# Late w_ada chunks inside the heads, the last pair's gather ahead of its down products, the last 2 MB of expert weights in two transfers, and the first tile's sum in PSUM

**Profiler page.** One profiled execution on the slowest core, in us unless ns is written; L12 is line 12 of the kernel. 1 busy time (PEld: TensorE's weight loads), 2 busy tenths in 40 slices (PEclk: granted clock), 3 DMA queues, 4 the chain that ended last, 5 costly groups with the idle time before them and its releaser, 6 DMA issues. The chain is left out here.

```text
span 1521.2 us, 19879 instructions
## 1 busy us (share of the span) xinstructions
PE 1421.0 (93%) x8029; PEld 843.9 (55%) x8029; DVE 585.2 (38%) x979; ACT 446.5 (29%) x589; POOL 39.4 (3%) x81
## 2 busy tenths in 40 slices
PE   9999999999999999988988988989889999899998
PEld 9987897344434433333323433423334788788887
DVE  4984556210210221120210210210212685777765
ACT  5654533121112112112111111111102546454343
POOL 2000030000000000000000000000000022000000
PEclk9999999999999999999999999999999999999999
DMA  8597899999999999999999999999999451646552
GB/s 285 181 291 251 283 321 378 417 428 428 428 429 428 428 430 430 428 429 428 430 429 430 428 429 429 430 429 428 430 428 342 137 184 56 205 155 194 194 189 88
DMA packets 126952, 516.60 MB, mean 340 GB/s; under 512 B 6895, under 2 KB 95312, under 8 KB 102288
## 3 DMA queue, kind: packets, MB, share of 16 engines
q1 hardware_dynamic: 126032, 513.72, 84.8%
q10 hardware_dynamic: 864, 2.10, 0.5%
HBM read 514.75 MB, written 1.05 MB: 339 GB/s over the span
## 5 line engine op out<-in xcount | busy, mean ns | idle before, releaser
L1336 PE MATMUL ps<-ring,xg 128*64 128x512 f32 x1456 | 324.8, 595 | 25.1 <-DMA ring<-in_expert_w_up 22.1
L1485 DVE TENSOR_TENSOR glu<-ps,bupT 128x512 f32<-128x512 f32 x32 | 22.1, 692 | 718.8 <-PE ps L1345 718.8
L1336 PEld LDWEIGHTS ps<-ring,xg 128*64 128x64 f32 x1456 | 102.4, 137 | 241.5 <-issue 191.4
L88 ACT ACTIVATE hrow<-ps 128x1024 f32<-128x1024 f32 x32 | 32.8, 1024 | 472.3 <-PE ps L1336 472.3
L1361 PE MATMUL ps<-ring,act 128*64 128x512 f32 x608 | 136.2, 595 | 0.0
L2238 PE MATMUL ps<-h_halves,w_hi 128*128 128x512 f32 x352 | 122.1, 392 | 0.1
L2349 DVE TENSOR_TENSOR w_lo<-ring,w_hi 128x2048 fp32r<-128x2048 f32 x36 | 82.5, 2291 | 53.9 <-ACT w_hi L88 53.9
L1336 PE MATMUL ps<-more,xg 128*64 128x512 f32 x416 | 93.0, 595 | 8.7 <-DMA more<-in_expert_w_up 7.5
L2243 PE MATMUL ps<-h_halves,w_lo 128*128 128x256 f32 x348 | 97.5, 280 | 0.0
L88 ACT ACTIVATE w_hi<-ring 128x2048 fp32r<-128x2048 f32 (+1 forms) x38 | 70.9, 1866 | 71.9 <-PE ps L2243 31.1
L88 ACT ACTIVATE y<-ps 64x512 f32<-64x512 f32 x64 | 37.9, 592 | 181.8 <-PE ps L1361 181.5
(11 more groups left out here) (424 smaller groups left out, 2250.5 us busy)
## 6 DMA issues: line engine op xcount, KB each, us to landing
ring<-in_expert_w_up SPq DMA_DIRECT2D x91, 2048.0 KB, 36.1
ring<-in_expert_w_down SPq DMA_DIRECT2D x38, 2048.0 KB, 38.9
more<-in_expert_w_up SPq DMA_DIRECT2D x26, 2048.0 KB, 35.4
more<-in_expert_w_down SPq DMA_DIRECT2D x16, 2048.0 KB, 38.7
ring<-in_w_in SPq DMA_DIRECT2D x28, 1024.0 KB, 7.9
ring<-in_w_ada SPq DMA_DIRECT2D x24, 1024.0 KB, 5.4
x_xT_xn<-in_expert_w_up SPq DMA_DIRECT2D x11, 2048.0 KB, 36.7
ring<-in_w_gu SPq DMA_DIRECT2D x22, 1024.0 KB, 5.1
```

Source lines behind the costliest of these rows:

```text
L88: return nc.scalar.activation(out, x, ACT.Copy)
L1336: last = nc.tensor.matmul(up[a2 * CAP:(a2 + 1) * CAP, u, :], k.xg[:, q, h * CAP:(h + 1) * CAP], w[:, c:c + 512], start=(q == 0), stop=(q = ...
L1485: link(nc.vector.tensor_tensor(k.glu[:, :, :, :], g, b[:, 0].to_broadcast(wide), ALU.add))
```

**Timings so far.**

- median of 3 runs: 1520.72 us (1519.65 to 1525.38)
- profiled execution: 1522.91 us, span 1521.2 us
- TensorE busy: 1421.0 us, 93%
- VectorE, ScalarE busy: 585.2 us (38%), 446.5 us (29%)
- 1100 to 1140 us (experts): TensorE busy 34.82 of 40 us, DMA share 1.00 at 427 GB/s
- 1160 to 1170 us (end of experts): TensorE busy 10.00 of 10 us, 291 GB/s
- 1180 to 1190 us (norms of the second block): TensorE busy 6.79 of 10 us
- 1300 to 1320 us (start of `output`): TensorE busy 17.28 of 20 us, granted clock 0.91
- all other stretches after 1160 us: granted clock 1.00

**Task.**

```python
def moe(h, router_w, router_b, w_up, b_up, w_down, b_down):
    gates = jax.nn.softmax(top_vals, axis=-1)
    ...
    def expert_block(args):
        xblk, e = args
        hcat = xblk @ w_up[e] + b_up[e]
        x_glu = jnp.minimum(hcat[:, 0::2], SWIGLU_LIMIT)
        x_lin = jnp.clip(hcat[:, 1::2], -SWIGLU_LIMIT, SWIGLU_LIMIT)
        act = x_glu * jax.nn.sigmoid(SWIGLU_ALPHA * x_glu) * (x_lin + 1.0)
        return act @ w_down[e] + b_down[e]
    ...
    out = jax.ops.segment_sum(contrib, tok_sorted, num_segments=N)

h = layer_norm(DEEPNORM_ALPHA * h + ffn, ln2_g[l], ln2_b[l])
...
mod = c_act @ w_ada[l] + b_ada[l]
sh1, sc1, g1, sh2, sc2, g2 = jnp.split(mod[:, None, :], 6, axis=-1)
h = ada_norm(x, norm1_g[l], sh1, sc1)
proj = h @ w_in[l]
...
mixed = jnp.concatenate([y_na, y_mla, y_conv], axis=-1)
mixed = rms_norm(mixed.reshape(b, t, OUT_GROUPS, HEAD_DIM), ...).reshape(b, t, D_MIX)
x = x + g1 * (mixed @ w_out[l])
h2 = ada_norm(x, norm2_g[l], sh2, sc2)
gt, up = jnp.split(h2 @ w_gu[l], 2, axis=-1)
x = x + g2 * ((jax.nn.silu(gt) * up) @ w_down[l])
```

**Change tried.** Six edits. In the last pair both halves of the last gather go ahead of both down products, through banks 5 and 6 as in the other pairs. The last 2 MB of down weights come as two transfers, each with a semaphore. The first tile's sum is now also formed in PSUM, in banks 4 and 7, and the layer norm reads it there. The first projection waits for each token tile apart. Two of the four late `w_ada` chunks are multiplied inside the heads, and the sums of the first eight head groups are taken one head earlier. In `output`, the split of the second `w_out` chunk stands behind the split of the turned tokens.

```diff
 N_ADA = 10
-N_LATE_ADA = 4
+LATE_ADA = (22, 23, 20, 21)
+N_LATE_ADA = len(LATE_ADA)
 ADA_FROM = 8
...
     w = a["w_ada_2"][0].rearrange("(k p) n -> p k n", p=P)
-    for c in range(2 * N_ADA, 2 * N_ADA + N_LATE_ADA):
+    for c in LATE_ADA:
         out.append((w[:, :, c * CH:(c + 1) * CH], 8, CH))
...

-def token_major(nc, out, w, xT, kt, n):
+def token_major(nc, out, w, xT, kt, n, wait):

     for t in range(TT):
+        wait(t)
         for q in range(kt):
...

+def late_ada(nc, k, pe, n):
+
+    w = last_arrived(k, pe, L_ADA + n)
+    for q in range(KD):
+        at = 32 * (q % 4)
+        last = nc.tensor.matmul(k.ps[at:at + 32, 7 - n // 2, (n % 2) * CH:(n % 2 + 1) * CH],
+                                k.cact[:, q:q + 1].to_broadcast([P, 32]), w[:, q, :],
+                                start=(n % 2 == 0 and q < 4), stop=(n % 2 == 1 and q >= 4), skip_group_check=True)
+    last.then_inc(k.last_used, 1)
+
+
 def fill(nc, k, bank, moving, n):
...
     gate_ready, gT_done = sem("gate_ready"), sem("gate_turned")
-    gd, ang_ready = sem("gate_diag"), sem("angles")
+    gd = sem("gate_diag")
     gb_done = k.gb_done
...
             lim = float(np.nextafter(np.float32(np.pi), np.float32(0)))
-            nc.gpsimd.tensor_scalar(k.ang[:, :, :], k.ang[:, :, :], lim, -lim, ALU.min, ALU.max).then_inc(ang_ready, 1)
+            nc.gpsimd.tensor_scalar(k.ang[:, :, :], k.ang[:, :, :], lim, -lim, ALU.min, ALU.max)

...

-def load_expert(k, sp, a, first, i):
+def load_expert(k, sp, a, first, i, parts=None):

...
         src = a["expert_w_down"][0, bass.ds(e, 1), j * 512:(j + 1) * 512, :].rearrange("e (p k) n -> p (e k n)", k=4)
-    sp.dma_start(expert_chunk(k, i), src).then_inc(k.expert_in[i % PLACES], 16)
+    if parts is None:
+        sp.dma_start(expert_chunk(k, i), src).then_inc(k.expert_in[i % PLACES], 16)
+        return
+    for half, landed in enumerate(parts):
+        s = slice(half * SLOT, (half + 1) * SLOT)
+        sp.dma_start(expert_chunk(k, i)[:, s], src[:, s]).then_inc(landed, 16)

...
     up, down, turned, rows, seT = k.ps[:, 0:2, :], k.ps[:, 2, :], k.ps[:, 3:5, :], k.ps[:, 5:7, :], k.ps[:, 7, 0:T]
-    scat = (up, rows)
+    scat, final = (up, rows), (k.ps[:, 4:8:3, :], rows)

...
                     refill(g * (2 * LOOPED), g * (2 * LOOPED * PAIR) + done, PLACES, LOOPED * PAIR + PLACES)
-                refill(2 * LOOPED * TURNS, done + 2 * LOOPED * TURNS * PAIR, PLACES, PAIR)
+                first, done = 2 * LOOPED * TURNS, done + 2 * LOOPED * TURNS * PAIR
+                refill(first, done, PLACES, PAIR - 1)
+                sp.wait_ge(used, done + 2 * (PAIR - PLACES))
+                load_expert(k, sp, a, first, PAIR - 1, (k.first_half, k.expert_in[(PAIR - 1) % PLACES]))

...
         def _(pe):
-            def scatter(added=()):
-                for t, out in enumerate(scat):
+            def scatter(outs=scat, fresh=True):
+                for t, out in enumerate(outs):
                     for half in range(2):
                         last = nc.tensor.matmul(out[:, half, :], k.selT[:, t * P:(t + 1) * P],
-                                                k.y[:, half * 512:(half + 1) * 512], start=t not in added, stop=True)
+                                                k.y[:, half * 512:(half + 1) * 512], start=fresh, stop=True,
+                                                skip_group_check=True)
                     last.then_inc(sc_done, 1)
+
+            def sum_so_far(t):
+                for half in range(2):
+                    nc.tensor.matmul(final[t][:, half, :], k.ident[:, :], k.acc[:, t, half * 512:(half + 1) * 512],
+                                     start=True, stop=False, skip_group_check=True)

...

-            def down_weights(r, turn, at, n, h, halves=(0, 1)):
+            def down_weights(r, turn, at, n, h, halves=(0, 1), last_chunk=False):
                 if 0 in halves:
...
                 for j in (2 * v + w for v in halves for w in range(2)):
-                    if j % 2 == 0:
-                        chunk = expert_arrived(k, pe, r, turn, at * PAIR + 2 * UP_CHUNKS + 2 * h + j // 2)
+                    i = at * PAIR + 2 * UP_CHUNKS + 2 * h + j // 2
+                    if last_chunk and j % 2 == 0:
+                        pe.wait_ge(k.first_half, r * 16 + 32)
+                        chunk = expert_chunk(k, i)
+                    elif last_chunk or j % 2 == 0:
+                        chunk = expert_arrived(k, pe, r, turn, i)
                     w = chunk[:, (j % 2) * 2048:(j % 2 + 1) * 2048]
...
                 units_turned(n, 1)
+                if tail:
+                    pe.wait_ge(hot_ready, n + 2)
+                    pe.wait_ge(acc_done, n * 2 + 4)
+                    for half in range(2):
+                        gather(nc, k, 5, range(4 * half, 4 * half + 4)).then_inc(g_done, 1)
                 down_weights(r, turn, at, n, 0)
...
                 last.then_inc(selps_done, 1)
-                pe.wait_ge(hot_ready, n + 2)
                 if tail:
-                    pe.wait_ge(act_ready, n * 2 + 2)
-                    gather(nc, k, 3, range(KD // 2)).then_inc(g_done, 1)
                     down_weights(r, turn, at, n, 1, (0,))
-                    gather(nc, k, 3, range(KD // 2, KD)).then_inc(g_done, 1)
-                    down_weights(r, turn, at, n, 1, (1,))
+                    pe.wait_ge(selT_ready, n + 2)
+                    sum_so_far(0)
+                    down_weights(r, turn, at, n, 1, (1,), True)
                 else:
+                    pe.wait_ge(hot_ready, n + 2)
                     pe.wait_ge(acc_done, n * 2 + 4)
...
             pe.wait_ge(acc_done, extra * (2 * pairs) + 2 * pairs + 2)
-            for half in range(2):
-                nc.tensor.matmul(rows[:, half, :], k.ident[:, :], k.acc[:, 1, half * 512:(half + 1) * 512],
-                                 start=True, stop=False)
+            pe.wait_ge(xg_ready, extra * (2 * pairs) + 2 * pairs + 2)
+            sum_so_far(1)
             pe.wait_ge(selT_ready, extra * pairs + pairs + 1)
             pe.wait_ge(y_ready, extra * (2 * pairs) + 2 * pairs + 1)
-            scatter((1,))
-            fill(nc, k, 7, k.gB[:, 0, 0:512], 1)
+            scatter(final, False)
+            fill(nc, k, 2, k.gB[:, 0, 0:512], 1)

...
                         .then_inc(sig_ready, 1)
+                if tail:
+                    gathered(n + 1, rows)
                 out_rows(n, 0)
...
                 act_copy(nc, k.selT[:, :], seT).then_inc(selT_ready, 1)
-                gathered(n + 1, turned if tail else rows)
+                if not tail:
+                    gathered(n + 1, rows)
                 out_rows(n, 1)
...
             dve.wait_ge(sc_done, extra * (2 * pairs) + (2 * pairs + 1))
-            dve.wait_ge(acc_done, extra * (2 * pairs) + (2 * pairs + 1))
-            collect(0)
-            dve.wait_ge(acc_done, extra * (2 * pairs) + (2 * pairs + 3))
             for half in range(2):
-                ins = nc.vector.bn_stats(k.stats[:, 0, half, :], k.acc[:, 0, half * 512:(half + 1) * 512])
+                ins = nc.vector.bn_stats(k.stats[:, 0, half, :], final[0][:, half, :])
             start(ins)
...
         k.ln_var, k.ln_root, k.turned, k.hT_ready, k.sums, k.roots, k.evac)
+    hT_front = sem("hT_front")
     ck_n, ck_t, ck_ready, na_n, na_t, naT_ready = (sem(n) for n in (
...
         def _(sp):
-            load_last(k, sp, EARLY, L_ADA + len(LATE))
+            load_last(k, sp, EARLY, L_ADA + 2 + len(LATE))

...
                 out = k.ps[:, BANK[i], :]
-                last = token_major(nc, out, w, hT, KD, n) if i < L_CONV else feature_major(nc, out, w, hT, KD, 2)
-                last.then_inc(k.last_used, 1)
+                token_major(nc, out, w, hT, KD, n, tile_turned).then_inc(k.last_used, 1)
+
+            def tile_turned(t):
+                pe.wait_ge(hT_ready, 4 + t + 1)
+                pe.wait_ge(hT_front, t + 1)

...
                                  start=True, stop=True).then_inc(bm_done, 1)
+            pe.wait_ge(x_ready, 1)
             fill(nc, k, 4, k.gB[:, 0, 0:512], 2)
...
                 fill(nc, k, 7, k.gB[:, 0, 0:512], 1 + t)
-            pe.wait_ge(hT_ready, 4 + 2 * TT)
             projection(0)
...
                 if i == heads - 1:
-                    fill(nc, k, 7, k.gB[:, 0, 0:512], 1)
+                    pe.wait_ge(cv_out, 1)
+                    late_ada(nc, k, pe, 0)
                 turn(i)
...
             values(heads - 1)
+            late_ada(nc, k, pe, 1)

...

-            act.wait_ge(hT_ready, 4 + 2 * TT)
+            act.wait_ge(hT_ready, 4 + TT)
+            act.wait_ge(hT_front, TT)
             for half in range(2):
...
             dve.wait_ge(k.ln_in, 32 + 16 * len(k.late_loads))
-            own = k.flat[:, 2560:2560 + D]
+            own = (k.ps[:, 4:8:3, :], k.ps[:, 5:7, :])
             for half in range(2):
```

(39 more changed lines are left out.)

**Estimate beforehand.** Experts bound by weight transfers until the last pair; there and in the second block TensorE waits only at hand-overs. Terms +2.7 - 0.6 + 1.6 - 1.8 - 0.9 = +1.0 gave 1521.7 us, range 1517.5 to 1525.5.

**Effect.** Run time stayed within half a per cent, up by 0.21%.

The changed kernel takes 1526.86 us (median of 20 runs, 1523.42 to 1530.3); the kernel before, run beside it, takes 1523.74 us (20 runs). The ratio is 1.0021, with a 95% interval from 1.0013 to 1.0029: slower by 3.2 us, between 2.0 and 4.4. The profiled execution of the changed kernel took 1525.41 us, its span 1523.6 us.

What follows compares the result with a forecast made beforehand.

Steps and rivals of the forecast that it cites:

- the heads, forecast at +1.6 us: Last heads: sums ahead of the last maximum add 2.5 us, about 1 us returns at the end; net +1.6 us.
- strongest way to a slower kernel: Heads' new wait lowers the clock and output gives nothing back: about 1526 us; chance of slower 0.03.
- The tail of the experts, forecast +2.7 us: Last pair: about 1.2 us of copy wait, 1.8 us of added passes, 0.3 us back; net +2.7 us.
- Both terms: Expert tail: about 1.2 us of wait for the down-bank copy shows; four added matmul passes take about 1.8 us.
- The norms, forecast -0.6 us: First projection: had waited 0.50 us; starting its tiles one by one gives back 0.6 us.
- The start of the output block, forecast -1.8 us and -0.9 us for the clock: Output: ScalarE's 2.43 us wait on w_out's transfer goes, -1.8 us; less time at the lower clock, -0.9.
- The clock's term: With less idle, the lower-clock stretch may shrink, worth up to 1.8 us; half taken, -0.9.

**Why the prediction was right or wrong.**

**The outcome.** Forecast was 1521.7 us, within 1517.5 to 1525.5, that is 1.0 us over the 1520.72 us known then, and no change beyond 0.5%. Measured were 1526.86 us beside 1523.74 us of the kernel before: slower by 0.21% (0.13 to 0.29). The direction and "within 0.5%" held; the size (3.2 us, not 1.0) did not, and the time lies above the range. Some 3 us of the miss in time are the base: 1520.72 us was a median of three runs, and over 20 runs the kernel before has 1523.74.

**The main cause** is the move of the mixer's sums of eight head groups ahead of the last head's maximum. From the copy of the conv rows to the output block (the last heads) the changed kernel's trace takes 13.78 us, that of the kernel before 8.91. With only this move undone the stage takes 8.91 us again and the kernel 1521.3 us beside 1522.03 of before: ratio 1.0003 (0.9992 to 1.0013), where the whole change has 1.0021 (1.0013 to 1.0029). The rival, that the two w_ada chunks inside the heads cost the time by themselves, falls with the same run, since they were still there. With this move alone, made in the kernel before, the stage took 10.47 us and the kernel 1523.32 us (ratio 1.0014, 1.0001 to 1.0027): about a third of the stage's loss is the move by itself, the rest comes with the chunks.

**The step that failed: the heads, forecast at +1.6 us, were +4.87 us.** The mechanism was named: 2.5 us of sums in front of the maximum, with the last exponential, turn and values hanging on it (the turn waits 2.44 us). Two things were missing in the sum: what the wait does to the clock, which is the greater part, and the chunk at the block's end.

- The wait also lowered TensorE's clock. It was granted at 0.50 (1.2 GHz of 2.4) from 1292 to 1300 us, 10.2 us in all; the last 16 value matmuls took 3.59 us and not 2.0, the w_ada chunk 1.94 and not 1.07. With three matmuls nobody reads in the wait, the clock stayed at 1.00 and the stage took 11.31 us: 2.47 us of the loss are the clock. The forecast had kept this for its strongest way to a slower kernel, "about 1526 us", instead of the likeliest case. That this number is near the measured one is partly luck: the output block did give 2.4 us back, and the base was 3 us off. Part 1 of the page "TensorE: Matmul & The Clock Gate" of the Trainium skill says that "the default state is throttled, and activity releases the throttle"; the trace agrees, with 1.00 ahead of the wait of 2.44 us, 0.50 behind it, and 1.00 again after 10.2 us, through most of which TensorE had worked.
- The second w_ada chunk follows the last values. While VectorE still had the sums to do there, TensorE's 1.07 us were hidden. With the sums gone from the end, the block ends with that chunk. In the kernel before, the same move of the sums without the chunks cost 1.56 us in this stage; the 3.31 us less are the chunk at half clock (1.94 us) and last values that took 2.25 us and not 3.59, since the clock fell later there. Whether the chunks or chance set when it fell isn't known: in two more kernels with the heads of the change the stage took 13.17 and 13.99 us. Two edits that were priced one by one cost more together.

**The tail of the experts, forecast +2.7 us, was +2.48 us** in the traces: 28.91 us against 26.43. Both terms are seen, the wait for the copy of `y` (0.98 us, forecast 1.2) and the four new passes (1.9 us from their start to the next product's, forecast 1.8), and TensorE had no wait for the last 2 MB that the split transfer could have hidden. With the old tail back in the changed kernel the stage took 26.89 us; the timed ratio, 1.0019 and not 1.0021, does not show the gain.

**The norms, forecast -0.6 us, were -0.67 us**: the projection starts without the wait of 0.50 us.

**The start of the output block, forecast -1.8 us and -0.9 us for the clock, was -2.72 + 0.34 = -2.38 us.** The size is about right, one term was left out. ScalarE's wait of 2.43 us for w_out's transfer is gone since TensorE frees the slots earlier: with ScalarE's order alone put back, the first products began only 0.47 us later. The clock's term came too: in the same kernel the stage from there on took 23.43 us, 1.04 less than the 24.47 of before, into which most of a stretch of 3.4 us at half clock had fallen. But the whole change takes 24.81 us there, 1.38 more than with the old order, since TensorE waits 1.18 us for the later split of the second chunk. The reordering of ScalarE's copies therefore costs, by this one trace, about 0.9 us.

**What nobody forecast: +2.16 us in the gate and up products**, whose code is the same. Their 128x512 matmuls took 399 ns each, not 392, at a granted clock of 1.00. It isn't settled what sets this. Four traces with the changed TensorE program were slow throughout, two with the old one fast, with both kinds seen on one chip; on another chip, a kernel with the sums put back and 16 narrow matmuls added ahead was fast, and one with the changed TensorE program, differing only in ScalarE's order, was fast (347 ns a pair of matmuls) for the first part and slow (353 ns) for the rest. So it can switch within one execution and is not a property of the program alone.

**What stays open.** The stages of the traces add up to +6.4 us, the timed runs to +3.2 (2.0 to 4.4). The granted clock differs between executions: its mean was 0.9961 over 20 runs of the changed kernel, 0.9973 over 35 of the one before, 0.9988 with the sums put back and 0.9985 with the matmuls in the wait. Within the changed kernel's 20 runs it goes with the time, from 0.993 at 1530.3 us to 0.998 at 1523.47 us. One trace of each kernel is therefore not its median run, and the two views do not rank the kernels alike: with the matmuls in the wait the stages are +3.9 us over before and the timed runs, by their ratio, +3.5; with the old tail they are +4.7 and +2.9. What makes up the 3 us between the traces and the timed runs, and whether the pace of the gate and up products varies between executions, was not measured.

**What to carry to other kernels.**

In a software pipeline, work taken from the end of a loop and put ahead of the operation that the next engine waits for delays that engine by its full length (2.5 us of sums, a wait of 2.44 us), and costs more if TensorE's clock falls in it: price what runs at half clock behind the wait. Ask of work called hidden what hides it, and whether another edit of the same change takes that away. Compare traces stage by stage: an unequal start or a pace that differs in untouched code was as large here as an edit.

**What the runs showed of the hardware.**

- Waits of 2.44 us (three traces) and 2.53 us (one) on a TensorE that had been busy were followed by a granted clock of 0.50 for 10.2 and 6.8 us; six matmul passes in the wait kept it at 1.00. A wait of 2.31 us at 1182 us in the kernel before was not followed by a fall.
- The clock also fell with no wait right ahead of it: in the kernel with 16 narrow matmuls it fell for 3.4 us right behind their 3.76 us, from 1301.4 us.
- The same stream of 128x512 and 128x256 matmuls ran at 346 to 348 or at 352 to 354 ns a pair (means over 5 us), with no wait and the clock at 1.00 in both, and changed from one to the other in the middle of a stage.
- Thirty-two fp32 passes with 128x128 weights and 32 moving columns took 3.76 us, 118 ns each; 32 passes with 128x32 weights and 256 columns took 1.93 us, 60 ns each, both at a clock of 1.00. So the moving columns do not set that order. The second kind has a quarter of the weights and goes to four parts of the bank in turn; which of the two makes it faster was not measured.
